# Loading the first projection weights ahead of the fourth token tile, and projecting first halves of two chunks between the transposes

**Trace summary.** The page is one execution under the profiler, slowest core; times in us unless marked ns, Lnnn a source line. Parts: engine busy times, 40 slices in busy tenths (PEclk is TensorE's granted clock), DMA queues, the critical chain, the costliest instruction groups (busy, mean ns, idle before and its releaser), DMA issues.

```text
span 739.5 us, 15815 instructions
## 1 busy us (share of the span) xinstructions
PE 671.4 (91%) x6748; PEld 492.5 (67%) x6748; DVE 363.7 (49%) x774; ACT 224.1 (30%) x568; POOL 108.0 (15%) x138
## 2 busy tenths in 40 slices
PE   6999999899989979888799999999988899999933
PEld 5874788788867777777755447765544577777711
DVE  3430026999237988675632131555666622222217
ACT  5250113333425343455421011433312022222224
POOL 0040000000074940000000000000000234343210
PEclk9999999999999999997799999999999999999976
DMA  8933305000220010024035603123659699999635
GB/s 281 347 115 108 120 1 170 1 0 1 66 68 4 5 61 4 11 59 172 8 114 140 270 0 114 32 83 113 229 204 385 247 375 408 406 407 403 258 141 226
DMA packets 43530, 113.87 MB, mean 154 GB/s; under 512 B 10203, under 2 KB 14741, under 8 KB 42156
## 3 DMA queue, kind: packets, MB, share of 16 engines
q1 hardware_dynamic: 38004, 102.18, 37.7%
q0 software_dynamic: 4864, 8.53, 3.2%
q10 hardware_dynamic: 592, 2.13, 0.7%
HBM read 105.88 MB, written 16.24 MB: 165 GB/s over the span
## 4 chain that ended last, share of the span: by engine, by line
PE 74%; DVE 20%; issue 3%; DMA 2%; ACT 2%; SPq 0%; POOLq 0%; ACTq 0%; DVEq 0%
PE bank L962 52%; PE bank L1714 8%; PE bank L966 6%; PE bank L1728 4%; PE bank L1700 3%; DVE arena L2189 1%; DVE arena L2354 1%; DVE arena L2386 1%; PE bank L1722 1%; DMA arena<-pair_d 1%; DVE arena L2248 1%; DVE arena L2275 1%; DVE arena L2712 1%; ACT arena L1914 1%; DVE arena L2266 1%
## 5 line engine op out<-in xcount | busy, mean ns | idle before, releaser
L962 PE MATMUL bank<-arena 64*64 64x64 f32 (+14 forms) x4948 | 503.3, 304 | 42.5 <-DMA arena<-pair_d 10.4
L962 PEld LDWEIGHTS bank<-arena 64*64 64x64 f32 (+4 forms) x4948 | 358.6, 157 | 176.8 <-issue 110.5
L1714 PEld LDWEIGHTS bank<-arena 128*64 128x64 f32 x1024 | 57.1, 135 | 20.1 <-issue 20.1
L917 POOL DMA_INDIRECT arena<-hn_d,arena x16 | 16.7, 1046 | 335.6 <-DVE arena L2648 315.4
L966 PE MATMUL bank<-arena 128*128 128x128 f32 (+4 forms) x392 | 55.3, 293 | 10.6 <-DMA arena<-in_tables 4.8
L966 PEld LDWEIGHTS bank<-arena 128*128 128x128 f32 (+4 forms) x392 | 48.6, 162 | 22.3 <-issue 6.4
L1714 PE MATMUL bank<-arena 128*64 128x128 f32 x1024 | 62.0, 272 | 0.6 <-DVE arena L2672 0.6
L2672 DVE TENSOR_TENSOR arena<-bank,arena 128x512 f32<-128x512 f32 x32 | 22.0, 692 | 53.3 <-PE bank L1700 53.3
L1819 ACT COPY arena<-bank 128x260 f32<-128x260 f32 x40 | 14.8, 376 | 103.4 <-PE bank L962 103.4
L921 POOL DMA_INDIRECT pair_d<-arena x32 | 31.8, 993 | 60.5 <-ACT arena L2055 51.4
L1728 PE MATMUL bank<-arena 128*64 128x512 f32 x128 | 34.5, 618 | 0.9 <-ACT arena L2051 0.9
(11 more groups left out here) (262 smaller groups left out, 573.5 us busy)
## 6 DMA issues: line engine op xcount, KB each, us to landing
arena<-in_w_exp_gate SPq DMA_DIRECT2D x32, 512.0 KB, 11.3
arena<-in_w_exp_up SPq DMA_DIRECT2D x32, 512.0 KB, 12.5
arena<-in_w_exp_down SPq DMA_DIRECT2D x32, 512.0 KB, 13.1
arena<-in_w_in SPq DMA_DIRECT2D x4, 2048.0 KB, 9.0
arena<-in_x_prompt SPq DMA_DIRECT2D x8, 512.0 KB, 5.4
arena<-in_w_out SPq DMA_DIRECT2D x2, 2048.0 KB, 8.2
arena<-in_cache_mem_k SPq DMA_DIRECT2D x8, 512.0 KB, 7.7
arena<-in_cache_mem_v SPq DMA_DIRECT2D x8, 512.0 KB, 3.8
```

The costliest lines, as they stand in the source:

```text
L917: pool.indirect_dma_start(dst, None, hn_d, bass.IndirectOffsetOnAxis(rows.bitcast(U32), 0), bounds_check=NT - 1, oob_is_err=False).then_in ...
L962: last[0] = pe.matmul(out, lhsT, rhs, start=start, stop=stop, skip_group_check=True)
L1714: ins = pe.matmul(o[BS * g:BS * g + BS, 0:2 * BS].rearrange("p (a f) -> p a f", a=2), rows[:, k, :], w[:, 0:2, lo:lo + BS], start=k == 0, ...
```

**Starting point.**

| what | value |
|---|---|
| time, median of three runs | 738.3 us |
| span of the profiled execution | 739.5 us |
| TensorE busy | 671.4 us (91%) |
| VectorE busy | 363.7 us (49%) |
| ScalarE busy | 224.1 us (30%) |
| share of TensorE in the chain that ended last | 74% |
| moved by DMA | 113.87 MB, mean 154 GB/s |

**Computes.**

```python
# one layer of a decoder trunk; 512 prompt tokens and 8 sampled tokens, width 1024, all float32
h = rms_norm(x, norm_mix)
proj = h @ w_in                     # 1024 x 2560: 14 chunks of 128 columns for the RWKV part, 6 for attention
p_rwkv, p_swa = proj[..., :1792], proj[..., 1792:]
...                                 # time mixing with LoRA decay, gate; sliding-window attention
mk, mv = memory_kv(mem, lp)         # rms_norm(mem) @ w_ck, @ w_cv
x = x + y
x = x + memory_cross_attention(rms_norm(x, norm_cross), mk, mv, lp)
x = x + hierarchical_moe(rms_norm(x, norm_ffn), lp)
```

**Patch.** Among the loads, the first half of the first weights (two chunks, 1 MB) is issued ahead of token tile 3 and of the sampled tokens. On TensorE the first half of chunk 12 is projected ahead of tile 3's transposes, and the first half of chunk 13 behind tile 4's, followed by the second half of chunk 12. Both first halves wait only for tile 2. The plan of banks follows the new order. The second half of chunk 13 stays where chunk 13 was.

```diff
--- before.py
+++ after.py
@@ -55,7 +55,9 @@
 
 
 RAW_CHUNKS = (12, 13, 14, 15)
-FRONT_ORDER = [("proj", 12), ("rstd", 0), ("par", 0), ("proj", 13), ("rows", 0), ("proj", 14), ("lora_in", 0), ("proj", 15), ("mT", 0), ("lora", 0), ("mem", 0),
+START_ORDER = (("xT", 0), ("xT", 1), ("xT", 2), ("proj", 12, 0), ("xT", 3), ("xT", 4), ("proj", 13, 0),
+               ("proj", 12, 1))
+FRONT_ORDER = [("rstd", 0), ("par", 0), ("proj", 13), ("rows", 0), ("proj", 14), ("lora_in", 0), ("proj", 15), ("mT", 0), ("lora", 0), ("mem", 0),
                ("proj", 4), ("proj", 5), ("proj", 6), ("proj", 7), ("proj", 0), ("pre", 0), ("proj", 1), ("pre", 1),
                ("sums", 0), ("post", 0), ("proj", 2), ("sums", 1), ("pre", 2), ("post", 1), ("proj", 3), ("proj", 8),
                ("sums", 2), ("pre", 3), ("post", 2), ("proj", 9), ("proj", 10), ("sums", 3), ("post", 3),
@@ -114,6 +116,11 @@
 FINAL_ORDER = (4, 1, 0, 2, 3)
 
 
+def halves_left(j):
+
+    return [s for s in range(2) if ("proj", j, s) not in START_ORDER]
+
+
 def tile_rows(t):
     return P if t < TILES else NS
 
@@ -131,11 +138,11 @@
 def bank_plan():
 
     g = []
-    for t in range(TILES + 1):
-        g += [(("xT", t, i), "v") for i in range(2)]
+    for what, n, *half in START_ORDER:
+        g += [(("xT", n, i), "v") for i in range(2)] if what == "xT" else [(("proj", n, half[0]), "a")]
     for what, n in FRONT_ORDER:
         if what == "proj":
-            g += [(("proj", n, s), "a") for s in range(2)]
+            g += [(("proj", n, s), "a") for s in halves_left(n)]
         elif what == "rstd":
             g += [(("rstd", i), "v") for i in range(2)]
         elif what == "par":
@@ -656,11 +663,12 @@
             sp.dma_start(x[:, 0, :], A["x_prompt"][0, 0:P, :]).then_inc(s_x[0], 16)
             sp.dma_start(ident, c[:, 0:P]).then_inc(s_first, 16)
             load_gain(0, "norm_mix", s_gain)
-            for t in range(1, TILES):
+            for t in range(1, 3):
                 sp.dma_start(x[:, t, :], A["x_prompt"][0, t * P:(t + 1) * P, :]).then_inc(s_x[t], 16)
-            sp.dma_start(x[0:NS, 4, :], A["x_sample"][:, 0, :]).then_inc(s_x[4], 16)
             _, s, src, k = loads[0]
             sp.dma_start(weights(("w_in", 3))[:, :, 0:2 * P], src[:, :, 0:2 * P]).then_inc(s_wfirst, 16)
+            sp.dma_start(x[:, 3, :], A["x_prompt"][0, 3 * P:4 * P, :]).then_inc(s_x[3], 16)
+            sp.dma_start(x[0:NS, 4, :], A["x_sample"][:, 0, :]).then_inc(s_x[4], 16)
             sp.dma_start(weights(("w_in", 3))[:, :, 2 * P:], src[:, :, 2 * P:]).then_inc(s_w[s], 16)
             sp.dma_start(srow[0:NS, :], A["state_rwkv_shift"][0]).then_inc(s_par, 16)
             r = 0
@@ -974,8 +982,7 @@
                     mm(o[:, :], ident, arena[:, at["swamask"]:at["swamask"] + 512])
 
 
-            pe.wait_ge(s_first, 16)
-            for t in range(TILES + 1):
+            def tokens_turned(t):
                 R = tile_rows(t)
                 pe.wait_ge(s_x[t], 16)
                 for i in range(2):
@@ -1107,10 +1114,16 @@
                     close()
                 by_token(0, 0)
 
-            done(pe, ("xT", 4, 1))
+            pe.wait_ge(s_first, 16)
+            for what, n, *half in START_ORDER:
+                if what == "xT":
+                    tokens_turned(n)
+                else:
+                    done(pe, ("xT", 2 if half[0] == 0 else 4, 1))
+                    project(n, half)
             for what, n in FRONT_ORDER:
                 if what == "proj":
-                    project(n)
+                    project(n, halves_left(n))
                 elif what == "rstd":
                     norms_spread()
                 elif what == "par":
@@ -1836,9 +1849,10 @@
                     o = filled(act, ("tok", t, i))
                     act.copy(tokXs[t % 2][i], o[:, :]).then_inc(evac["a"], 1)
 
+            from_psum([key for key in START_ORDER if key[0] == "proj"], projected)
             for what, n in FRONT_ORDER:
                 if what == "proj":
-                    from_psum([("proj", n, s) for s in range(2)], projected)
+                    from_psum([("proj", n, s) for s in halves_left(n)], projected)
                 elif what == "last":
                     from_psum([("proj", j, n) for j in (18, 19)], projected)
                 elif what == "lora_in":
```

**Predicted.** TensorE was taken to bound the stage from the first projection on; an earlier start of about 1.6 us, then a wait of about 2 us at the second norm product, netted +1.8 us: 740.3 us predicted, range 738.3 to 742.8.

**After the run.** The edit cost 0.97% of the run time.

The changed kernel takes 748.0 us (median of seven runs, 743.98 to 752.77) where the kernel before takes 738.89 us (seven runs, 736.47 to 741.58). The ratio is 1.0097, with a 95% interval of 1.0063 to 1.0132: slower by about 1%. The profiled execution has a span of 746.2 us against 739.5 us, 6.7 us longer. The two medians lie 9.1 us apart: in the runs that have both, the device time is 1.8 to 1.9 us above the span, so the profiled execution of the kernel before would count as about 741.3 us (an estimate), one of its slower ones. The profiles can explain 6.7 us; the other 2.4 us lie in the scatter of the runs.

What follows compares the result with a forecast made beforehand.

Steps and rivals of the forecast that it cites:

- The transfers: Loads at the start: first weights land at 11.8 us instead of 13.4, so the projections start about 1.6 us earlier.
- The way to the other side: Memory prompt lands 2 us earlier or the bank is free in time: early start stands alone, 737.2 us; chance of faster 0.09.
- The new wait: Second norm product: TensorE arrives at 26.9 us and waits about 2 us, until 28.97, for ScalarE to empty the bank.
- The clock after the wait: Behind the new wait: if it lowers the granted clock, half speed for some 3.5 us adds 1.7 us more.
- the likeliest case: Chunk 13's second half done at 33.7 us instead of 31.9: +1.8 us, without the 1.7 us of lowered clock.
- All that follows moves by the difference: After chunk 13's second half: everything later is bound by TensorE and moves by +1.8 us.

**Why the prediction was wrong.**

**The main cause.** The kernel became 1% slower (748.0 us, ratio 1.0097) because the change made TensorE wait for ScalarE, and the wait lowered TensorE's clock. The new order puts the result of chunk 12's first half eight places ahead of the second norm product (8x8, for the sampled tokens). The eight banks of PSUM are used in turn, so that product can't start until ScalarE has copied the result out, and ScalarE first waits for the memory prompt (landed at 25.9 us) and squares it. TensorE stands idle for 3.37 us until 29.1 us, its granted clock falls to 0.50 in that idle time, and the next work runs at half speed until about 34.6 us. With ScalarE's three copies moved ahead of the memory prompt, and loads and order as in the change, the kernel took 742.13 us, a ratio of 1.0007 (0.998 to 1.0034) to the kernel before, where the change has 1.0097. With the wait put alone into the kernel before, it took 751.04 us, a ratio of 1.0127; TensorE stood idle for 6.15 us there.

**The transfers: right.** The forecast was that the weights would land at 11.8 us and the projections start about 1.6 us earlier. They landed at 11.8 us, and the first product started at 12.03 us instead of 13.49. With the wait removed, the transposes of the memory rows, up to which TensorE does the same work in both kernels, start at 44.52 us instead of 45.86. But these 1.3 us are not the early start. It gained 1.7 us there (first product at 11.77 us instead of 13.49), and 2.0 us of transposes of tiles 3 and 4, done before while TensorE waited for the weights, now stand behind the first products. What is left of the lead comes from the clock: the kernel before ran at 0.50 for 3.4 us at this place, some 1.7 us of loss, and this execution at 1.00. Another execution with the same order of loads and first products (the one with products put into the wait) took 2.1 us longer over its first sixteen records, so it isn't shown that the change brings this gain each time.

**The way to the other side: not borne out.** The forecast said that with the bank free in time the early start would stand alone, at 737.2 us, some 1.1 us faster. Its own terms gave less: TensorE at the second norm product at 26.9 us, against 23.6 + 3.5 = 27.1 us for the same work before, a gain of 0.2 us. Measured with the bank free in time: no gain that stands clear of the noise (ratio 1.0007).

**The new wait: right in place, cause and end, too short.** The prediction had TensorE reach the second norm product at 26.9 us and go on at 28.97, when ScalarE's first copy is done. It went on at 29.1 us, but had arrived at 25.73. The estimate allowed 1.5 us for the transposes of tiles 3 and 4, which took 2.0, and took over the slow stretch of the kernel before, in which the first chunk and the norms ran at a mean granted clock of 0.83. In the changed kernel TensorE was granted 1.00 from 12.03 to 25.73 us. A faster arrival at a fixed release only makes the wait longer, so the work saved came back as idle time. By itself the error in the wait's length cost the forecast only 0.1 us, since the release came nearly when it was forecast.

**The clock after the wait: the step that failed.** The prediction named the fall of the clock, priced it at 1.7 us and left it out of the likeliest case, a delay of 1.8 us (738.3 + 1.8 = 740.1 us; it gave 740.3). The fall came in the profiled run of the change and in that of the kernel before with the wait added. In the change the stretch at 0.50 lasted 6.8 us, not 3.5. Against the changed kernel without the wait, the transposes of the parameters, next behind the second norm product, start 3.9 us later (29.62 against 25.73), which is the wait and the small product at half speed behind it, and the stretch from there to the transposes of the memory rows takes 2.2 us more (21.01 against 18.79). When TensorE was given products to do in the wait, the clock stayed at 1.00 and that stretch took 18.79 us. So the fall comes from the idle time. This fits the Trainium skill, "TensorE: Matmul & The Clock Gate", What's actually happening: the clock is set by how busy the array has been recently, and the throttled state is the default. Up to the transposes of the memory rows the change thus costs -1.3 + 3.9 + 2.2 = +4.8 us (50.63 - 45.86 = 4.77; the three terms are differences between the same points, so they add up by construction). The forecast had +1.8 there. Of the 3.0 us that it lacked, 2.2 us are the lower clock behind the wait, 0.5 us the small product at half speed and 0.1 us the later release; the rest is rounding in its terms.

**"All that follows moves by the difference": wrong by 2 us.** The delay of 4.77 us was carried unchanged for 150 us (a block of products that started at 198.16 us starts at 202.93), but it grew to 6.7 us in the recurrence of the time mixing. There TensorE runs short products and often waits for VectorE (up to 2.0 us). In the changed kernel's profile the granted clock falls in two stretches, in which the kernel before had 1.00:

```profile
221.80:226.80 5.00, 5.00 (x116) 0.66 0.59 219
266.80:271.80 5.00, 4.95 (x142) 0.67 0.53 213
```

With the wait removed the first of these was still there, and it gave back the lead of 1.3 us. It was there, too, with products put into the wait (first row below), and not in the kernel before with the wait alone (second row), which had neither:

```profile
221.30:226.30 5.00, 5.00 (x128) 0.70 0.62 221
```
```profile
227.10:232.10 5.00, 3.87 (x137) 1.00 0.59 217
```

So these falls don't come from the wait. Three executions with the new order had the first fall, two with the old order had none, and between the transposes of the memory rows and the end of the recurrence the three lost 2.0, 1.5 and 1.2 us and the one with the wait alone nothing. That would fit a cost of the new order of some 1.5 us that comes from its timing; as each kernel was profiled once, chance isn't ruled out, and the cause stays open. The seven timed runs of the change spread over 9 us, and time goes with clock there: 743.98 and 744.14 us at a mean granted clock of 0.955 and 0.953, 752.77 us at 0.935. The recurrence makes up the difference between the 4.8 us ahead of it and the 6.7 us of the span, and is no part of the main cause.

**The range.** It ended at 742.8 us. The delay of 1.8 us and the 1.7 us of lower clock together give 741.8 us. With 4.8 us up to the transposes of the memory rows and the 2 us of the recurrence, the profiled span was 6.7 us longer, and the medians, scatter included, 9.1 us apart.

**What to carry to other kernels.**

When results rotate through a fixed number of banks, an operation moved ahead also changes which earlier result each later operation waits for. List, for every result near the change, the one that held its bank, the engine that must empty it, and what that engine waits for in its own order. Here it was enough to give ScalarE its three copies ahead of its wait for the memory prompt. Also ask whether work that an earlier start pushes back was free where it stood: the 2.0 us of transposes were done while TensorE waited for weights, and moving them cost as much as the earlier start gained. Count an idle gap of some 3 us on TensorE at more than its length when the trace shows that such a gap has lowered the clock, and put that into the likeliest case.

**What the runs showed of the hardware that was not expected.**

- The stretch at the lower clock that followed an idle time varied in length. In the kernel before, 1 us of idle time was followed by 3.4 us at 0.50; that the one causes the other isn't shown. After 3.4 us of idle time in the changed kernel it was at 0.50 for 6.8 us, and after 6.2 us in the kernel before with the wait it lasted some 10 us, both counted from the fall during the wait. The changed kernel had idle times of 0.7 and 1.1 us ahead of its first products and showed no fall there.
- The granted clock in the rows doesn't tell everything at the start of an execution. The same first sixteen records took 3.75 and 3.76 us in two kernels and 5.85 us in a third, and the rows said 1.00 in all three. There the mean duration of a record (0.23 us against 0.37) was the better sign.
